# Where the residual's upper and lower rows start within 256 bytes, in a split-fp32 two-block kernel

## The chip, the cores and the metric

One core of one Trainium2 chip runs the whole program. The metric is the device time of one execution in microseconds (us). The kernel before took 2574.75 us, the median of three runs (2574.29 to 2575.72).

## The reference, cut to what matters

Two transformer blocks over 256 tokens of width 2048, the first one with 16 meta tokens in front. The parts whose matrix products the change touches:

```python
# first block
z = rmsnorm(h, norm2_w) @ mlp_w1                     # 2048 -> 8192
h = h + jnp.square(jax.nn.relu(z)) @ mlp_w2
# second block, x = the first one's output after its last norm
proj = x @ w_in            # DSA queries, latent, index, MoBA q/k/v and two gates
...                        # attention, merge, w_out, layer norm
y = swiglu(x, w_ffn_in, w_ffn_out)                   # 2048 -> 2 x 5632 -> 2048
```

Everything is fp32, and each product is made from upper and lower parts: x = x_hi + x_lo and w = w_hi + w_lo, all four in a rounded fp32 format (fp32r). Three of the four partial products are kept: w_hi·x_hi, w_hi·x_lo and w_lo·x_hi.

## The kernel before

The activations lie transposed in SBUF: 16 chunks of 128 features, feature on the partition, token along the row, an upper row of 256 tokens and a lower row of 256 tokens for each chunk. The weights (some 460 MB over the program) stream from HBM into four `raw` buffers on SP's queue. ScalarE rounds each piece of 1024 columns to `w_hi` (L1438), VectorE makes `w_lo` from what is left (L2091), and TensorE waits for a piece on the semaphore `lo_made`. That wait, the PSUM banks' `bank_free` and the source order of the program set the order of all work. Nothing is planned by a cost model.

There are three forms of product on TensorE:

- **wide** (L693, L694; `pair` with `wide=True`): the weight is stationary (128 x 128), and one matmul streams upper and lower row together, 512 columns; a second one streams the upper row against `w_lo`, 256 columns. Both add to one PSUM bank. It is used in the MLP's way up and in the second and third part of the FFN's way up, 1920 such pairs.
- **narrow** (L696, L697, L698; `pair` otherwise): three matmuls of 256 to 272 columns with the weight stationary: w_hi on the upper row, w_hi on the lower row, w_lo on the upper row.
- **broad** (L725, L726, L727; `broad_piece`): 128 tokens of the activation are stationary and 512 weight columns stream.

Each matmul loads its own stationary operand (LDWEIGHTS). A piece of weights covers four chunks, so four consecutive chunks are worked through before the next four: `EIGHTS` halves are the chunks 0 to 3, 4 to 7, 8 to 11 and 12 to 15. In some stretches other short matmuls (attention, transposes) are put between two pieces; the text calls them side steps.

Places within a row of SBUF are told here in words of 4 bytes, modulo 64 words (256 bytes). The buffer `x_rows` begins at word 0 by that count, `w_hi` and `w_lo` begin at word 0 too, and every weight block in them lies at word 0. In `x_rows` live three layouts in turn: `xa` (L166, chunks 576 words apart, from word 36, the lower row 284 words behind, so upper 36 and lower 0), `x_even` (L167, packed 512 words a chunk, from word 36, so upper and lower both at 36) and `x_held` (L168, packed, both at 60). The buffers xk, xh, xm and xf (L190 to L193) lie at 60, xb and xo at 56, and xd at 56, 8, 24, 40 for the upper rows and 0, 16, 32, 48 for the lower rows of four consecutive chunks.

`x_even` is written by `turned_high` (L1506, ScalarE) and `turned_low` (L2126, VectorE) for the norms n2T and nfT, and by `renorm_high` and `renorm` (L2030, L2904) for the FFN; it is read through `from_even` (L746) by the wide pairs, by the narrow products of the DSA, MoBA and gate projections, and by `held(x_even)` (L1210) as the stationary operand of the two MoBA value groups.

Of the kernel before, what the change touches and what calls it, by code (L numbers as in the profile page):

```python
# [5 lines left out]
F32 = mybir.dt.float32  # L6
F32R = mybir.dt.float32r
ACT = mybir.ActivationFunctionType
ALU = mybir.AluOpType
AX = mybir.AxisListType  # L10

P = 128
D = 2048
DC = D // P
SEQ = 256
# [32 lines left out]
PAIR = 576  # L48
LOW_AT = 284
EDGE = 4  # L50
EVEN = 36
# [12 lines left out]
V_LG, V_LB, V_IG, V_IB = 96, 144, 192, 193  # L64
# [78 lines left out]
def program(nc, A, out):  # L143
    ph, steps = plan()
    with ExitStack() as ctx:
# [18 lines left out]

        x_rows = sb("xa", [P, EVEN + DC * PAIR], F32R)
        xa = x_rows[:, EVEN:].rearrange("p (c n) -> p c n", c=DC)[:, :, 0:2 * LOW_AT].rearrange("p c (a n) -> p c a n", a=2)[:, :, :, 0:TOK]  # L166
        x_even = x_rows[:, EVEN:EVEN + DC * 2 * SEQ].rearrange("p (c a n) -> p c a n", c=DC, a=2)  # L167
        x_held = x_rows[:, HELD:HELD + DC * 2 * SEQ].rearrange("p (c a n) -> p c a n", c=DC, a=2)  # L168
        ht = sb("ht", [P, 2, D])
        k_mem = sb("k_mem", [P, H_MEM, SEQ])  # L170
# [3 lines left out]
        vec = sb("vec", [P, 194])  # L174
        ut = sb("ut", [P, 2, SEQ])
        rt = sb("rt", [P, 2, SEQ])
# [17 lines left out]
        xd = over("xd", [P, DC, 2, 264])  # L194
# [85 lines left out]
        mv = st[:, 48:52].rearrange("p (a b) -> p a b", a=2)  # L280
# [38 lines left out]
        re_sum, re_scaled, re_line, re_hi, re_lo, ff_half = sem("re_sum"), sem("re_scaled"), sem("re_line"), sem("re_hi"), sem("re_lo"), sem("ff_half")  # L319
# [37 lines left out]
        NORMED = {"n1": 0, "ckv": 6}  # L357
        HEADS = {"dsa": 0, "moba": H_DSA, "mem": H_DSA + H_MOBA}
        TURN_W = {"n2T": V_N2, "nfT": V_FIN, "l0T": V_LG, "l1T": V_LG + 16}
        TURN_TO = {"n2T": x_even, "nfT": x_even, "l0T": xd, "l1T": xa}  # L360

        def step_bank(key):
            n = steps[key]
            return ps[:, BANKS + n % BANKS, :]
# [282 lines left out]
        def _(pe):  # L647
# [19 lines left out]
            def pair(bs, bd, ts, td, rhs, n, blocks=EIGHTS, ready=None, one=False, between=None, wide=False):  # L667


                for bi, chunks in enumerate(blocks):  # L670
                    for half in range(2):
                        p = 2 * (bs + bi) + half
                        opens, closes = bi + half == 0, bi == len(blocks) - 1 and half == 1
                        if between is not None and p == 0:
                            pe.wait_ge(first_lo, 1)
                        else:
                            pe.wait_ge(lo_made, bd * 2 + (p + 1))
                        for u in range(1 if one else 2):
                            if opens:
                                open_tile(ts + u, td)  # L680
                            if opens and u == 1 and between is not None:
                                between()
                            o = tile_ps(ts + u, 2 * SEQ if wide else n)
                            for ci, c in enumerate(chunks[4 * half:4 * half + 4]):
                                if ready is not None and u == 0:
                                    ready(c)
                                w = slice(P * ci, P * ci + P) if one else slice(256 * ci + P * u, 256 * ci + P * u + P)
                                hi, lo = w_hi[:, p % CUT, w], w_lo[:, p % CUT, w]
                                x = rhs(c)
                                x_hi, x_lo = x[:, 0], x[:, 1]  # L690
                                if wide:

                                    nc.tensor.matmul(o, hi, x.rearrange("p a n -> p (a n)"), start=opens and ci == 0, stop=False)  # L693
                                    ins = nc.tensor.matmul(o[:, 0:SEQ], lo, x_hi, start=False, stop=closes and ci == 3)  # L694
                                    continue
                                nc.tensor.matmul(o, hi, x_hi, start=opens and ci == 0, stop=False)  # L696
                                nc.tensor.matmul(o, hi, x_lo, start=False, stop=False)  # L697
                                ins = nc.tensor.matmul(o, lo, x_hi, start=False, stop=closes and ci == 3)  # L698
                        ins.then_inc(piece_done, 1)
                        slot()  # L700
# [29 lines left out]
            def group(bs, bd, ts, td, lhs, fours=FOURS, ready=None, seed=None):  # L730

                for bi, chunks in enumerate(fours):
                    m = len(chunks) // 2
                    for half in range(2):
                        broad_piece(2 * (bs + bi) + half, bd * 2, ts, td, lhs, chunks[m * half:m * half + m],
                                    bi + half == 0, bi == len(fours) - 1 and half == 1, ready, seed)
                        slot()
# [6 lines left out]
                return lambda c: xa[:, c, :, 0:n]  # L744

            def from_even(c):  # L746
                return x_even[:, c]

            def from_xd(c):
                return xd[:, c, :, 0:LNC]  # L750
# [4 lines left out]
            def held(buf, c0=0):  # L755

                return lambda c, tb: (buf[:, c0 + c, 0, P * tb:P * tb + P], buf[:, c0 + c, 1, P * tb:P * tb + P])
# [449 lines left out]
            side[0] = dsa_side()  # L1207
            straight(ph["moba"], 0, 8, from_even, SEQ)
            for g in range(2):
                group(ph["mv"].b0 + 4 * g, 0, ph["mv"].t0 + 2 * g, 0, held(x_even))  # L1210
            finish()

            def moba_side():
# [204 lines left out]
        def _(act):  # L1418
# [18 lines left out]
            def copy(dst, src, **kw):  # L1437
                return nc.scalar.activation(dst, src, ACT.Copy, **kw)  # L1438
# [67 lines left out]
            def turned_high(name, s):  # L1506

                key = (name, s)
                act.wait_ge(step_done, steps[key] + 1)
                for i in range(2):  # L1510
                    c = 2 * s + i
                    w = TURN_W[name] + c
                    ins = copy(TURN_TO[name][:, c, 0, 0:SEQ], step_bank(key)[:, i * SEQ:(i + 1) * SEQ], scale=vec[:, w:w + 1])
                ins.then_inc(turned_hi, 1)

            def square_group(name, t0, g):
# [506 lines left out]
            def renorm_high():  # L2023

                for s in range(2 * DC):
                    yield from slots(renorm_slot(s) - renorm_slot(s - 1))
                    if s % 2:
                        c = s // 2
                        act.wait_ge(re_line, c + 1)
                        nc.scalar.activation(x_even[:, c, 0], rt[:, c % 2], ACT.Identity, bias=vec[:, V_LB + 16 + c:V_LB + 17 + c]).then_inc(re_hi, 1)  # L2030

            side[0] = renorm_high()
            ff_down(0)
# [20 lines left out]
        def _(dve):  # L2054
# [7 lines left out]
            V = nc.vector  # L2062
# [63 lines left out]
            def turned_low(name, s):  # L2126

                key = (name, s)
                dve.wait_ge(turned_hi, TURNED[name] + s + 1)
                for i in range(2):  # L2130
                    c = 2 * s + i
                    w = TURN_W[name] + c
                    to = TURN_TO[name]
                    ins = V.scalar_tensor_tensor(out=to[:, c, 1, 0:SEQ], in0=step_bank(key)[:, i * SEQ:(i + 1) * SEQ], scalar=vec[:, w:w + 1],
                                                 in1=to[:, c, 0, 0:SEQ].bitcast(F32), op0=ALU.mult, op1=ALU.subtract)
                taken(ins, key)

            def turns(name):
# [761 lines left out]
            def renorm():  # L2900

                def low(c):
                    dve.wait_ge(re_hi, c + 1)
                    V.scalar_tensor_tensor(out=x_even[:, c, 1], in0=rt[:, c % 2], scalar=vec[:, V_LB + 16 + c:V_LB + 17 + c],  # L2904
                                           in1=x_even[:, c, 0].bitcast(F32), op0=ALU.add, op1=ALU.subtract).then_inc(re_lo, 1)

                dve.wait_ge(piece_done, 2 * (f.b0 + 32))
                for s in range(2 * DC):
                    yield from slots(renorm_slot(s) - renorm_slot(s - 1))
                    c = s // 2  # L2910
                    x = rt[:, c % 2]
                    if s % 2:
                        dve.wait_ge(re_scaled, c + 1)
                        V.scalar_tensor_tensor(out=x, in0=rsb[:, 1], scalar=vec[:, V_LG + 16 + c:V_LG + 17 + c], in1=x,
                                               op0=ALU.mult, op1=ALU.add).then_inc(re_line, 1)
                        if c > 0:
                            low(c - 1)
                        continue
                    if c >= 2:
                        dve.wait_ge(re_lo, c - 1)  # L2920
                    V.tensor_tensor(x, xa[:, c, 0, 0:SEQ].bitcast(F32), xa[:, c, 1, 0:SEQ].bitcast(F32), ALU.add).then_inc(re_sum, 1)
                    dve.wait_ge(re_sum, c + 1)
                    V.tensor_tensor(x, x, rsb[:, 0], ALU.mult).then_inc(re_scaled, 1)
                yield
                low(DC - 1)
# [90 lines left out]
```

## Time and profile before

| | before |
|---|---|
| median of three runs | 2574.75 us |
| span of the profiled execution | 2573.8 us |
| TensorE busy with matmuls | 2555.9 us, 99% of the span |
| TensorE weight loads | 2297.6 us, 89% |
| VectorE busy | 1572.9 us, 61% |
| ScalarE busy | 1189.7 us, 46% |
| mean granted TensorE clock | 0.998 |
| DMA | 182 GB/s mean |

Matmuls overlap in the records (one begins while the one before still drains), so a matmul's own duration is not what it costs. What it costs in a stream is the distance from its start to the next start, called its pitch below. It can be worked out from a view of a stretch that lists how many matmuls touch the stretch: the last one or two of the stretch before still drain into it, so the pitch is (length of the stretch + mean duration of one) / count.

### The profile page before, as it was taken

The page shows a single profiled execution, that of the slowest core. Times are in us where ns is not written, and L with a number is a line of the kernel's source. Part 1 is how long each engine was busy: PE and PEld are TensorE (multiplying, and loading weights), DVE is VectorE, ACT ScalarE, POOL GpSimd, SP SyncE. Part 2 cuts the span into 40 slices and gives each one's busy share as a digit, 9 for nine tenths or more (in the row PEclk, how much of TensorE's full clock was granted, in tenths as well). Part 3 has the DMA queues.
Part 4 walks back from the last instruction along what each step waited for, and adds up shares of the span by engine and source line. Part 5 has one row for each costly group of instructions (what it writes and reads, how often), then busy time and mean ns, then how long its engine had stood idle before and what let it go on. Part 6 is the DMA issues. An engine that isn't in the chain of part 4 may idle for free.

```text
span 2573.8 us, 41371 instructions
## 1 busy us (share of the span) xinstructions
PE 2555.9 (99%) x15948; PEld 2297.6 (89%) x15948; DVE 1572.9 (61%) x2178; ACT 1189.7 (46%) x1609; POOL 27.9 (1%) x70
## 2 busy tenths in 40 slices
PE   9999999999999999999999999999999999999998
PEld 7999988888888888899999999988999888888886
DVE  5444856556556555565565566666876776656665
ACT  5543545434444344544444454444544445445442
POOL 1000000000000000000000000000000000000000
PEclk9999999999999999999999999999999999999999
DMA  7664556666555665574455565565576577567753
GB/s 251 179 180 130 165 181 180 196 196 186 190 184 191 196 195 186 173 224 154 131 165 170 160 200 183 186 213 161 150 205 180 189 196 191 189 186 186 195 196 114
DMA packets 467782, 468.80 MB, mean 182 GB/s; under 512 B 9246, under 2 KB 384142, under 8 KB 466862
## 3 DMA queue, kind: packets, MB, share of 16 engines
q1 hardware_dynamic: 465600, 459.31, 58.5%
q0 software_dynamic: 2064, 7.82, 0.9%
q8 instruction: 86, 1.41, 0.2%
q14 instruction: 32, 0.26, 0.0%
HBM read 464.93 MB, written 2.10 MB: 181 GB/s over the span
## 4 chain that ended last, share of the span: by engine, by line
PE 97%; DVE 1%; ACT 1%; DMA 0%; issue 0%; SPq 0%; DVEq 0%; ACTq 0%
PE ps L693 17%; PE ps L696 11%; PE ps L697 11%; PE ps L698 11%; PE ps L725 11%; PE ps L727 11%; PE ps L726 11%; PE ps L694 9%; PE ps L789 1%; DMA region<-in_mem 0%; PE ps L1130 0%; PE ps L1101 0%; DVE w_lo L2091 0%; PE ps L1137 0%; PE ps L1173 0%; PE ps L1006 0%
## 5 line engine op out<-in xcount | busy, mean ns | idle before, releaser
L2091 DVE TENSOR_TENSOR w_lo<-raw,w_hi 128x1024 fp32r<-128x1024 f32 (+1 forms) x867 | 1047.5, 1219 | 766.0 <-ACT w_hi L1438 764.5
L1438 ACT ACTIVATE w_hi<-raw 128x1024 fp32r<-128x1024 f32 (+1 forms) x869 | 902.1, 1051 | 909.4 <-PE ps L727 410.1
L693 PE MATMUL ps<-xa,w_hi 128*128 128x512 f32 x1920 | 666.0, 391 | 0.0
L696 PE MATMUL ps<-xa,w_hi 128*128 128x256 f32 (+2 forms) x2112 | 607.4, 288 | 0.0
L698 PE MATMUL ps<-xa,w_lo 128*128 128x256 f32 (+2 forms) x2112 | 595.0, 282 | 0.0
L697 PE MATMUL ps<-xa,w_hi 128*128 128x256 f32 (+2 forms) x2112 | 593.4, 281 | 0.0
L694 PE MATMUL ps<-xa,w_lo 128*128 128x256 f32 x1920 | 537.3, 280 | 0.0
L693 PEld LDWEIGHTS ps<-xa,w_hi 128*128 128x128 f32 x1920 | 360.1, 188 | 79.6
L697 PEld LDWEIGHTS ps<-xa,w_hi 128*128 128x128 f32 x2112 | 398.4, 189 | 2.0 <-issue 1.0
L696 PEld LDWEIGHTS ps<-xa,w_hi 128*128 128x128 f32 x2112 | 397.2, 188 | 3.2 <-issue 2.0
L698 PEld LDWEIGHTS ps<-xa,w_lo 128*128 128x128 f32 x2112 | 396.5, 188 | 0.0
L694 PEld LDWEIGHTS ps<-xa,w_lo 128*128 128x128 f32 x1920 | 360.6, 188 | 0.3
L725 PE MATMUL ps<-w_hi,xh 128*128 128x512 f32 x512 | 200.3, 391 | 0.0
L727 PE MATMUL ps<-w_hi,xh 128*128 128x512 f32 x512 | 199.8, 390 | 0.0
L726 PE MATMUL ps<-w_lo,xh 128*128 128x512 f32 x512 | 199.8, 390 | 0.0
L725 PE MATMUL ps<-w_hi,xf 128*128 128x512 f32 x368 | 143.8, 391 | 0.2 <-DVE xf L2763 0.2
L727 PE MATMUL ps<-w_hi,xf 128*128 128x512 f32 x368 | 143.5, 390 | 0.0
L726 PE MATMUL ps<-w_lo,xf 128*128 128x512 f32 x368 | 143.5, 390 | 0.0
L727 PEld LDWEIGHTS ps<-w_hi,xh 128*128 128x128 f32 x512 | 96.1, 188 | 20.8
L725 PEld LDWEIGHTS ps<-w_hi,xh 128*128 128x128 f32 x512 | 96.1, 188 | 20.5
L726 PEld LDWEIGHTS ps<-w_lo,xh 128*128 128x128 f32 x512 | 96.1, 188 | 20.3
L725 PEld LDWEIGHTS ps<-w_hi,xf 128*128 128x128 f32 x368 | 69.1, 188 | 15.3 <-issue 0.5
(364 smaller groups left out, 2537.0 us busy)
## 6 DMA issues: line engine op xcount, KB each, us to landing
raw<-in_mlp_w SPq DMA_DIRECT2D x128, 1024.0 KB
raw<-in_w_in SPq DMA_DIRECT2D x106, 1024.0 KB
raw<-in_w_ffn_in SPq DMA_DIRECT2D x176, 512.0 KB
raw<-in_w_ffn_out SPq DMA_DIRECT2D x44, 1024.0 KB
raw<-in_w_out SPq DMA_DIRECT2D x32, 1024.0 KB
raw<-in_w_o_dsa SPq DMA_DIRECT2D x8, 1024.0 KB
raw<-in_w_o_moba SPq DMA_DIRECT2D x8, 1024.0 KB
raw<-in_w_kv_mem SPq DMA_DIRECT2D x7, 1024.0 KB
```

Of the source, the lines that this page charges most:

```text
L693: nc.tensor.matmul(o, hi, x.rearrange("p a n -> p (a n)"), start=opens and ci == 0, stop=False)
L694: ins = nc.tensor.matmul(o[:, 0:SEQ], lo, x_hi, start=False, stop=closes and ci == 3)
L696: nc.tensor.matmul(o, hi, x_hi, start=opens and ci == 0, stop=False)
L697: nc.tensor.matmul(o, hi, x_lo, start=False, stop=False)
L698: ins = nc.tensor.matmul(o, lo, x_hi, start=False, stop=closes and ci == 3)
L725: nc.tensor.matmul(o, x_hi, hi, start=opens and ci == 0 and seed is None, stop=False)
L726: nc.tensor.matmul(o, x_hi, lo, start=False, stop=False)
L727: ins = nc.tensor.matmul(o, x_lo, hi, start=False, stop=closes and ci == len(chunks) - 1)
L789: ins = nc.tensor.transpose(b[:, i * SEQ + tb * P:i * SEQ + tb * P + P], ht[:, tb, (2 * s + i) * P:(2 * s + i + 1) * P], ident[:])
L1438: return nc.scalar.activation(dst, src, ACT.Copy, **kw)
L2091: V.tensor_tensor(w_lo[:, ps_ % CUT, 0:n], raw[:, bs % RAW, n * half:n * half + n], w_hi[:, ps_ % CUT, 0:n].bitcast(F32), ALU.subtract).th ...
```

## The change

The packed view `x_even` is replaced by a function `even(c)` that gives the upper and lower row of chunk c. Four groups of four chunks have a base, a distance from chunk to chunk, and a distance from upper to lower row of their own. Modulo 64 words the rows then start at:

| chunks | upper before | lower before | upper after | lower after | runs of the 512 columns after |
|---|---|---|---|---|---|
| 0 to 3 | 36 | 36 | 0 | 0 | one |
| 4 to 7 | 36 | 36 | 32 | 0 | two |
| 8 to 11 | 36 | 36 | 0 | 32 | two |
| 12 to 15 | 36 | 36 | 16 | 0 | two |

The wide matmul's moving operand becomes a pattern of two runs of 256 words, and its output is written as the same 512 consecutive words of a PSUM bank. No instruction, wait, DMA or number of elements changes.

```diff
-        x_even = x_rows[:, EVEN:EVEN + DC * 2 * SEQ].rearrange("p (c a n) -> p c a n", c=DC, a=2)
+        EVEN_AT = ((0, 512, 256), (2080, PAIR, 288), (4416, PAIR, 288), (6736, PAIR, 304))
+
+        def even(c):
+            base, chunk, part = EVEN_AT[c // 4]
+            at = base + c % 4 * chunk
+            return x_rows[:, at:at + 2 * part].rearrange("p (a n) -> p a n", a=2)[:, :, 0:SEQ]
...
-                                    nc.tensor.matmul(o, hi, x.rearrange("p a n -> p (a n)"), start=opens and ci == 0, stop=False)
+                                    nc.tensor.matmul(o.rearrange("p (a n) -> p a n", a=2), hi, x, start=opens and ci == 0, stop=False)
...
             def from_even(c):
-                return x_even[:, c]
+                return even(c)
...
-                group(ph["mv"].b0 + 4 * g, 0, ph["mv"].t0 + 2 * g, 0, held(x_even))
+                group(ph["mv"].b0 + 4 * g, 0, ph["mv"].t0 + 2 * g, 0, lambda c, tb: (even(c)[:, 0, P * tb:P * tb + P], even(c)[:, 1, P * tb:P * tb + P]))
```

The writers of the rows (`turned_high`, `turned_low`, `renorm_high`, `renorm`) write to `even(c)` in the same way.

## Rows read from the trace of the kernel before

**Rows 1.** The page's busy times: engine, us and share of the span, instructions.

```profile
PE   2555.9 (99%) x15948; PEld 2297.6 (89%) x15948; DVE 1572.9 (61%) x2178; ACT 1189.7 (46%) x1609; POOL 27.9 (1%) x70
```

**Rows 2.** The page's chain that ended last, by engine.

```profile
PE 97%; DVE 1%; ACT 1%; DMA 0%; issue 0%; SPq 0%; DVEq 0%; ACTq 0%
```

**Rows 3.** Waits of TensorE, longest in total first.

```profile
PE ps L1147 <- ACT region L1438: 2.0, 2, 1.8
...
PE ps L696 <- DVE w_lo L2091: 0.7, 1, 0.7
```

**Rows 4.** Groups by form, TensorE: count, busy us, mean ns, idle before.

```profile
L693 PE MATMUL ps<-xa,w_hi 128*128 128x512 f32 x1920 | 666.0, 391 | 0.0
L694 PE MATMUL ps<-xa,w_lo 128*128 128x256 f32 x1920 | 537.3, 280 | 0.0
```

**Rows 5.** The same for 1097 to 1578 us, the DSA, MoBA and gate stages.

```profile
L697 PE MATMUL ps<-xa,w_hi 128*128 128x256 f32 x1072 | 300.3, 280 | 0.0
...
L725 PE MATMUL ps<-w_hi,xa 128*128 128x512 f32 x64 | 25.9, 405 | 0.0
```

**Rows 6.** Stretches (us; busy by engine (xcount); PEclk; DMA; GB/s): broad, stationary 60.

```profile
480.00:560.00 80.00, 80.00 (x352) 65.72 (x351) 41.44 (x39) 32.25 (x32) 0.00 (x0) 1.00 0.60 188
...
2010.00:2030.00 20.00, 20.00 (x90) 16.54 (x89) 14.57 (x24) 9.03 (x12) 0.00 (x0) 1.00 0.47 160
```

**Rows 7.** Stretches of narrow products on `x_even`: upper and lower at 36, 256 columns.

```profile
1136.00:1166.00 30.00, 30.00 (x255) 30.00 (x254) 17.93 (x21) 11.03 (x11) 0.56 (x1) 1.00 0.67 212
1503.00:1577.00 74.00, 74.00 (x637) 74.00 (x636) 46.34 (x51) 36.12 (x43) 0.57 (x1) 1.00 0.63 201
```

**Rows 8.** Stretches of narrow products elsewhere: xb and xo; `xa` 258; `xa` 272; `xa` from word 52.

```profile
1580.00:1666.00 86.00, 86.00 (x729) 86.00 (x728) 58.70 (x89) 36.16 (x45) 0.00 (x0) 1.00 0.57 182
1838.00:2006.00 168.00, 168.00 (x1429) 168.00 (x1428) 124.25 (x210) 75.54 (x92) 1.54 (x3) 1.00 0.70 191
84.00:124.00 40.00, 40.00 (x322) 40.00 (x321) 20.06 (x17) 25.36 (x28) 0.00 (x0) 1.00 0.59 163
270.00:286.00 16.00, 16.00 (x137) 16.00 (x136) 15.79 (x25) 7.47 (x12) 0.00 (x0) 1.00 0.41 132
```

**Rows 9.** Stretches of wide pairs.

```profile
570.00:650.00 80.00, 80.00 (x464) 70.46 (x463) 50.10 (x71) 39.26 (x57) 0.00 (x0) 1.00 0.60 184
2300.00:2470.00 170.00, 170.00 (x983) 149.68 (x982) 104.37 (x137) 84.92 (x122) 0.00 (x0) 1.00 0.70 186
```

**Rows 10.** In order of time (start us, us), broad with `x_even` stationary: first and last of twelve.

```profile
1334.16 0.39 PE L725 MATMUL ps<-w_hi,xa 128*128 128x512 f32 x1
...
1336.73 0.40 PE L727 MATMUL ps<-w_hi,xa 128*128 128x512 f32 x1
```

**Rows 11.** In order of time, narrow on xd: two starts twelve matmuls apart.

```profile
1786.62 0.28 PE L697 MATMUL ps<-xd,w_hi 128*128 128x258 f32 x1
...
1788.06 0.28 PE L697 MATMUL ps<-xd,w_hi 128*128 128x258 f32 x1
```

**Rows 12.** In order of time, merged, unrounded fp32, 512 columns: one run, then four runs.

```profile
252.88 1.45 PE L995 MATMUL ps<-region,ones 128*128 128x512 f32 x3
...
1248.45 1.88 PE L1183 MATMUL ps<-region 128*128 128x512 f32 x4
```

**Rows 13.** Groups by form: the one with four runs, mean ns of one.

```profile
L1183 PE MATMUL ps<-region 128*128 128x512 f32 x16 | 7.2, 592 | 0.0
```

**Rows 14.** VectorE's instructions on the rows: count, duration ns min/median/max, first and last start.

```profile
L2134 DVE SCALAR_TENSOR_TENSOR xa<-ps,vec,xa x48: 473/476/486, 333.7 to 1835.6; 128x256 fp32r<-128x256 f32 x48
...
L2904 DVE SCALAR_TENSOR_TENSOR xa<-rt,vec,xa x16: 476/478/482, 2020.7 to 2097.5; 128x256 fp32r<-128x256 f32 x16
```

More of the change, by code:

```diff
@@ L359, in program @@
         TURN_W = {"n2T": V_N2, "nfT": V_FIN, "l0T": V_LG, "l1T": V_LG + 16}
-        TURN_TO = {"n2T": x_even, "nfT": x_even, "l0T": xd, "l1T": xa}
+        TURN_TO = {"n2T": even, "nfT": even, "l0T": lambda c: xd[:, c], "l1T": lambda c: xa[:, c]}
         def step_bank(key):
@@ L1512, in turned_high @@
                     w = TURN_W[name] + c
-                    ins = copy(TURN_TO[name][:, c, 0, 0:SEQ], step_bank(key)[:, i * SEQ:(i + 1) * SEQ], scale=vec[:, w:w + 1])
+                    ins = copy(TURN_TO[name](c)[:, 0, 0:SEQ], step_bank(key)[:, i * SEQ:(i + 1) * SEQ], scale=vec[:, w:w + 1])
                 ins.then_inc(turned_hi, 1)
@@ L2029, in renorm_high @@
                         act.wait_ge(re_line, c + 1)
-                        nc.scalar.activation(x_even[:, c, 0], rt[:, c % 2], ACT.Identity, bias=vec[:, V_LB + 16 + c:V_LB + 17 + c]).then_inc(re_hi, 1)
+                        nc.scalar.activation(even(c)[:, 0], rt[:, c % 2], ACT.Identity, bias=vec[:, V_LB + 16 + c:V_LB + 17 + c]).then_inc(re_hi, 1)
             side[0] = renorm_high()
@@ L2132, in turned_low @@
                     w = TURN_W[name] + c
-                    to = TURN_TO[name]
-                    ins = V.scalar_tensor_tensor(out=to[:, c, 1, 0:SEQ], in0=step_bank(key)[:, i * SEQ:(i + 1) * SEQ], scalar=vec[:, w:w + 1],
-                                                 in1=to[:, c, 0, 0:SEQ].bitcast(F32), op0=ALU.mult, op1=ALU.subtract)
+                    to = TURN_TO[name](c)
+                    ins = V.scalar_tensor_tensor(out=to[:, 1, 0:SEQ], in0=step_bank(key)[:, i * SEQ:(i + 1) * SEQ], scalar=vec[:, w:w + 1],
+                                                 in1=to[:, 0, 0:SEQ].bitcast(F32), op0=ALU.mult, op1=ALU.subtract)
                 taken(ins, key)
@@ L2903, in low @@
                     dve.wait_ge(re_hi, c + 1)
-                    V.scalar_tensor_tensor(out=x_even[:, c, 1], in0=rt[:, c % 2], scalar=vec[:, V_LB + 16 + c:V_LB + 17 + c],
-                                           in1=x_even[:, c, 0].bitcast(F32), op0=ALU.add, op1=ALU.subtract).then_inc(re_lo, 1)
+                    V.scalar_tensor_tensor(out=even(c)[:, 1], in0=rt[:, c % 2], scalar=vec[:, V_LB + 16 + c:V_LB + 17 + c],
+                                           in1=even(c)[:, 0].bitcast(F32), op0=ALU.add, op1=ALU.subtract).then_inc(re_lo, 1)
                 dve.wait_ge(piece_done, 2 * (f.b0 + 32))
```

## The prediction

> **What bounds the kernel now.** I read the page's busy times first: TensorE has matmuls in flight for 2555.9 of 2573.8 us, 99% [rows 1]. The chain that ended last lies on TensorE for 97% [rows 2]. Its waits are small: the longest in total is 2.0 us, and for a weight piece it waited once for 0.7 us [rows 3]. So neither VectorE (61%) nor the weight stream sets the end, and only what TensorE's own stream costs counts. The granted clock is 1.00 in every stretch used here [rows 6 to 9], the 2.4 GHz level, so the clock gives nothing and takes nothing.
>
> The second step is the pitch, start to start, against the pure streaming time of N columns (N / 2.4 GHz: 213.3 ns for 512, 106.7 for 256). It is (length + mean duration) / count of a stretch.
> - Broad, weights moving from word 0, stationary at 60: (80 + 0.39)/352 = 228.4 ns, and (20 + 0.39)/90 = 226.6 ns [rows 6]. That is 13 to 15 ns over.
> - Narrow on `x_even`, both rows at 36: (30 + 0.28)/255 = 118.7 ns between side steps and (74 + 0.28)/637 = 116.6 ns in the loop without them [rows 7]. That is 10 to 12 ns over. The same form at the same places has two levels, so the place is not all that decides.
> - Wide pair: (80 + 0.335)/464 = 173.1 and (170 + 0.335)/983 = 173.3 ns a matmul [rows 9], 346.6 ns a pair with the second; 320 is streaming, 27 over.
>
> So some 7 to 10% of TensorE's time is neither streaming nor waiting, and the change can only act on this part.
>
> **Does place matter at all?** The two value groups of MoBA are broad with the stationary rows at 36. From the first to the last of twelve: (1336.73 - 1334.16)/11 = 233.6 ns [rows 10], 5.2 ns more than the 228.4 with the stationary at 60 [rows 6], all else alike. This is the only place where one form is seen at two places of one operand without another difference that I can name, and it shows that place can be worth 5 ns a matmul. The Trainium skill, "TensorE: Matmul & The Clock Gate", section "What happens when you issue a matmul", says that TensorE has two independent SBUF read ports, so that a weight load takes no bandwidth from a running matmul. By that rule the stationary's place should be worth nothing and the sum below would be 2574.75 less nothing; the trace does not agree, with 5.2 ns.
>
> **Part by part.** Affected are 1920 wide pairs [rows 4], 3 x 1072 = 3216 narrow matmuls and 3 x 64 = 192 broad ones [rows 5]. In the code 576 of the narrow ones (six gate pairs of 96) are in the loop at 116.6 ns; the other 2640 lie between side steps and I give them the 118.7.
>
> *Narrow.* After, three of four chunk groups have upper and lower rows at different places. Rows of that kind are `xa` (36 and 0): (168 + 0.28)/1429 = 117.8 ns for 258 columns, 10.3 over streaming's 107.5, although it holds its stretches beside VectorE's busiest work; `xa` with 272 columns: (40 + 0.29)/322 = 125.1, 11.8 over 113.3; `xa` from 52 and 16, 256 columns: (16 + 0.28)/137 = 118.8, 12.1 over [rows 8]; and xd, where the places change with each chunk: (1788.06 - 1786.62)/12 = 120.0, 12.5 over 107.5 [rows 11]. For equal places at a multiple of 8 words there are xb and xo at 56: (86 + 0.28)/729 = 118.4, 11.7 over [rows 8]. I take the 10.3 of the first, since it is the one long stretch in which only upper and lower differ and the place holds from chunk to chunk, as it does within each new group. Narrow becomes 106.7 + 10.3 = 117.0 ns: 2640 x (117.0 - 118.7) = -4.5 us, 576 x (117.0 - 116.6) = +0.2 us, together -4.3. Bounds: all at 116.6 gives -5.5; all at xd's excess, 106.7 + 12.5 = 119.2, gives 2640 x 0.5 + 576 x 2.6 = +2.8.
>
> *Wide.* The 512-column product starts at 0, 32, 0 or 16 in place of 36. The nearest row for 512 fp32r columns from word 0 is the broad one, 228.4 or 226.6; I take the 228.4, which most stretches show. With the 117.0 of its narrow partner a pair is 345.4, against 346.6: 1920 x -1.2 = -2.3 us. Bounds: 226.6 + 116.6 = 343.2 gives -6.5 us; above, see the rival with two runs.
>
> *Two runs.* In 1440 of the 1920 products (12 of 16 chunks) the columns come in two runs. No fp32r row has that. Unrounded fp32 at 512 columns has four runs against one: with 0.592 us for the last one's duration [rows 13], (1.45 - 0.592)/2 and (1.88 - 0.592)/3 are both 0.429 us a start [rows 12]. The breaks are free there, but that form streams at half the rate (512 columns in 0.43 us), so a break has time to hide. The other end is that a break costs what a new matmul costs over streaming. I take nothing for it, with that row, and keep the other end.
>
> *MoBA values.* Here the rows are stationary, and go from 36 to 0, 32, 0, 16 (upper) and 0, 0, 32, 0 (lower). I take the 228.4 of the good place: 192 x -5.2 = -1.0 us; if none is better, 0, and as much worse again, +1.0.
>
> *The writers.* ScalarE and VectorE write the same 256 elements in as many instructions; VectorE's take 473 to 486 ns over all places they write to [rows 14], so place does nothing to them. They stay beside TensorE's stream, which waited 0.7 us in all for the pieces VectorE makes [rows 3]. If one of them lengthened by 50 ns, VectorE's idle 39% [rows 1] covers it.
>
> Sum: -4.3 - 2.3 - 1.0 = -7.6 us. On the profiled execution's own time 2573.8 becomes 2566.2; the median of the runs lies 1 us above that span, so 2567 us is the forecast. The time from outside the span doesn't change.
>
> **Rivals.**
> *Nothing measurable.* The two levels at one place, 118.7 and 116.6 [rows 7], differ by more than most places do from one another. If the level hangs on what interrupted the stream before, and not on where rows lie, the narrow products keep their mean, the wide ones too, and only the MoBA values may give 1.0: 2574 us. For it speaks that all narrow excesses lie between 10 and 12.5 ns whatever the place; against it the 5.2 ns of the stationary rows. The Trainium skill, "Advanced Engine Details and Errata", section "Memory Cachelines", gives SBUF lines of 16 bytes and lets only a change of line cost something. All places here, before and after, are multiples of 16 bytes, so by that rule nothing changes either; the trace's 5.2 ns, between two such places, does not agree with it.
>
> *Slower: a break within a product costs a start.* At full rate the second run begins like a matmul of its own. A wide pair is then three starts of 256 columns. With all places now at multiples of 8 words, I price each at xb's 118.4 [rows 8]: 355.2 ns against 346.6, +8.6 x 1440 = +12.4 us. The 480 unbroken pairs are 228.4 + 118.4 = 346.8, +0.1; narrow at 118.4 gives 2640 x -0.3 + 576 x 1.8 = +0.2; MoBA values -1.0. Together +11.7: 2586 us. It decides the sign from a break price of 8.9 ns on, if the rest comes out as forecast (-7.6 + 1.44 x 8.9 = +5.2), and from 4.1 ns on if the narrow rows gain nothing (-0.7 + 1.44 x 4.1 = +5.2). For it speaks that the whole excess behaves like a cost per start (10 to 12 at 256, 13 to 15 at 512); against it the four-run row.
>
> *It does not do what it says.* Every operand keeps its count, and the places follow from the diff; the first group stays one run. What may fail is only that the different places are not what the 10.3 ns of `xa` come from: its 258 columns or the loop may be. That is the first rival's case.
>
> **How the numbers follow.** A measurement of this kernel tells about 0.2% from no change, that is 5.1 us; over 7248 affected starts it is 0.7 ns a start. Forecast (faster, about 2567): 0.40. Nothing measurable (2570 to 2580): 0.34. Slower (2580 and up): 0.26. The forecast's own range is 2574.75 - 5.5 - 6.5 - 1.0 = 2562 up to 2569.6. With the case of both signs taken in, the range runs from 2560 (a little below all lower bounds together, since the lowest excess need not have been seen) to 2586, the price of the slower rival.
>
> **What would show each step.** Right: in the changed kernel 570 to 650 us counts about 466 or more in place of 464 and a wide pair is near 345 ns; narrow between side steps is 117.0; MoBA values are 228; the FFN's first part on `xa`, which is untouched, stays 117.8. If the wide stretches lengthen while narrow ones do not, and the more so in the three groups with two runs, a break costs something. If the levels merely swap among stretches, the first rival holds. Wrong at its root would be a new wait of TensorE or another engine's durations changed. The forecast is wrong if multiples of 16 words are bad for moving rows that stream beside weights at word 0: no row shows both at the same place in both rows.

## The result and the profile after

The changed kernel took 2579.36 us in the median of 15 runs, the kernel before 2574.68 us beside it: a ratio of 1.0019 with a 95% interval of 1.0011 to 1.0026. It is slower by 4.7 us, clear of noise, though just short of the 0.2% that I had called measurable. The forecast was 2567 us.

The first views of the changed kernel are as before. In order: the busy times, TensorE's longest wait, and the groups by form (its lines lie five further down: L698, L699 are the wide pair, L701 to L703 narrow, L730 to L732 broad). The chain that ended last lies on TensorE for 96%, before for 97%.

```profile
PE   2559.3 (99%) x15948; PEld 2296.8 (89%) x15948; DVE 1573.1 (61%) x2178; ACT 1189.8 (46%) x1609; POOL 28.4 (1%) x70
```

```profile
PE ps L1152 <- ACT region L1443: 2.2, 3, 1.8
```

```profile
L698 PE MATMUL ps<-xa,w_hi 128*128 128x512 f32 x1920 | 669.0, 394 | 0.0
L699 PE MATMUL ps<-xa,w_lo 128*128 128x256 f32 x1920 | 534.5, 278 | 0.0
```

Against [rows 1, 3, 4]: the same counts of instructions, no wait of TensorE longer by more than 0.2 us, VectorE and ScalarE within 0.2 us. TensorE alone is busy 3.4 us longer, in a span that is 3.7 us longer (2577.5 against 2573.8), and the granted clock is 1.00 in every stretch used here. The stretches, with the same columns as [rows 6] and the same formula for the pitch, (length + mean duration) / count:

```profile
480.00:560.00 80.00, 80.00 (x352) 65.74 (x351) 41.45 (x39) 32.37 (x32) 0.00 (x0) 1.00 0.61 187
...
570.00:650.00 80.00, 80.00 (x461) 69.81 (x461) 50.30 (x71) 38.67 (x58) 0.00 (x0) 1.00 0.60 184
1510.00:1570.00 60.00, 60.00 (x508) 60.00 (x507) 38.91 (x43) 29.82 (x35) 0.57 (x1) 1.00 0.61 200
1840.00:2000.00 160.00, 160.00 (x1361) 160.00 (x1360) 118.33 (x202) 71.55 (x87) 1.54 (x3) 1.00 0.72 194
2310.00:2470.00 160.00, 160.00 (x921) 139.65 (x920) 97.98 (x132) 80.11 (x117) 0.00 (x0) 1.00 0.71 189
```

The untouched stages count exactly as before: broad 352, as in [rows 6], and the 258-column stage at (160 + 0.28)/1361 = 117.8 ns, as in [rows 8]. The wide pairs are at 2 x (160 + 0.335)/921 = 348.2 ns, against 346.6 of [rows 9], and the narrow products in the loop at (60 + 0.28)/508 = 118.7 ns, against 116.6 of [rows 7].

How steady this is shows in the starts of stages. First start of the second long wide stage and of the broad stage behind it, then of the gate stage and the one behind it, in order of time, the kernel before:

```profile
1383.88 0.28 PE L696 MATMUL ps<-xa,w_hi 128*128 128x256 f32 x1
...
1577.80 0.28 PE L696 MATMUL ps<-xb,w_hi 128*128 128x256 f32 x1
...
2296.28 0.40 PE L693 MATMUL ps<-xa,w_hi 128*128 128x512 f32 x1
...
2473.79 0.39 PE L725 MATMUL ps<-w_hi,xf 128*128 128x512 f32 x1
```

and the changed kernel:

```profile
1385.77 0.28 PE L701 MATMUL ps<-xa,w_hi 128*128 128x256 f32 x1
...
1581.46 0.28 PE L701 MATMUL ps<-xb,w_hi 128*128 128x256 f32 x1
...
2299.25 0.39 PE L698 MATMUL ps<-xa,w_hi 128*128 128x512 f32 x1
...
2477.53 0.39 PE L730 MATMUL ps<-w_hi,xf 128*128 128x512 f32 x1
```

The gate stage grew from 193.92 to 195.69 us, the wide stage from 177.51 to 178.28. In this way every stage can be subtracted, and most untouched ones repeat to 0.01 us (each wide stage of 88.75 us, for one, grew to 89.16):

| stage (lengths from first start to first start) | before | after | difference |
|---|---|---|---|
| six wide stages together | 666.5 | 669.5 | +3.02 |
| narrow, DSA and MoBA | 236.74 | 237.42 | +0.67 |
| narrow, gates | 193.92 | 195.69 | +1.76 |
| MoBA values | 49.71 | 49.45 | -0.27 |
| 258-column stage | 183.57 | 183.57 | 0.00 |

These make +5.2 us. The span differs by 3.7 only, chiefly because the short xd stage in front of the 258-column one took 34.25 us in the execution before and 33.03 in this one; the start of the program and two short stages make up the rest. No place in the xd stage was touched: in the profiled executions of all kernels below it takes 33.0 us or 34.3 to 34.6, without regard to what was changed. The kernel before, too, has its fifteen times in two bunches, near 2574.3 and near 2575.6 us.

Within a stage the four chunk groups have pitches of their own. First starts of five consecutive pieces in the gate loop, 24 narrow matmuls apart, the first at chunk 0:

```profile
1547.26 0.28 PE L701 MATMUL ps<-xa,w_hi 128*128 128x256 f32 x1
...
1550.13 0.28 PE L701 MATMUL ps<-xa,w_hi 128*128 128x256 f32 x1
...
1552.98 0.28 PE L701 MATMUL ps<-xa,w_hi 128*128 128x256 f32 x1
...
1555.81 0.28 PE L701 MATMUL ps<-xa,w_hi 128*128 128x256 f32 x1
...
1558.66 0.28 PE L701 MATMUL ps<-xa,w_hi 128*128 128x256 f32 x1
```

2.87, 2.85, 2.83 and 2.85 us over 24: 119.6 ns at 0/0, 118.8 at 32/0, 117.9 at 0/32, 118.8 at 16/0 (upper/lower). Wide pairs, averaged in the same way over all pieces without side steps: 348.3, 347.6, 350.5, 346.6. The group that is best as narrow, 0/32, is worst as wide. Of the wide numbers only that one, 350.5, stands well clear: in the kernel before, where all chunks have the same places, the pieces of a wide stage already rotate through 345.4, 347.1 and 347.5 ns, with 346.7 as their mean.

### The profile page after: what moved, and what is told of

It reads as the page before. It is cut to its first block, busy times and chain, and to the rows that moved or that the text cites. A ratio compares the mean times of both kernels' runs of the same rounds, so it can differ in the third digit from the quotient of the medians.

```text
span 2577.5 us, 41371 instructions
## 1 busy us (share of the span) xinstructions
PE 2559.3 (99%) x15948; PEld 2296.8 (89%) x15948; DVE 1573.1 (61%) x2178; ACT 1189.8 (46%) x1609; POOL 28.4 (1%) x70
## 4 chain that ended last, share of the span: by engine, by line
PE 96%; DVE 1%; DMA 1%; ACT 1%; issue 0%; SPq 0%; DVEq 0%; ACTq 0%
PE ps L698 17%; PE ps L701 11%; PE ps L702 11%; PE ps L703 11%; PE ps L730 11%; PE ps L732 11%; PE ps L731 11%; PE ps L699 9%; DMA raw<-in_w_kv_mem 1%; PE ps L794 1%; PE ps L1106 0%; PE ps L1135 0%; DVE w_lo L2096 0%; PE ps L1178 0%; PE ps L1011 0%; PE ps L1142 0%
## 5 line engine op out<-in xcount | busy, mean ns | idle before, releaser
L698 PE MATMUL ps<-xa,w_hi 128*128 128x512 f32 x1920 | 669.0, 394 | 0.0
L701 PE MATMUL ps<-xa,w_hi 128*128 128x256 f32 (+2 forms) x2112 | 608.7, 288 | 0.0
L703 PE MATMUL ps<-xa,w_lo 128*128 128x256 f32 (+2 forms) x2112 | 596.5, 282 | 0.0
L699 PE MATMUL ps<-xa,w_lo 128*128 128x256 f32 x1920 | 534.5, 278 | 0.0
L698 PEld LDWEIGHTS ps<-xa,w_hi 128*128 128x128 f32 x1920 | 360.3, 188 | 85.1
L701 PEld LDWEIGHTS ps<-xa,w_hi 128*128 128x128 f32 x2112 | 398.6, 189 | 3.2 <-issue 2.0
L703 PEld LDWEIGHTS ps<-xa,w_lo 128*128 128x128 f32 x2112 | 397.6, 188 | 0.0
L699 PEld LDWEIGHTS ps<-xa,w_lo 128*128 128x128 f32 x1920 | 360.8, 188 | 0.3
L730 PE MATMUL ps<-w_hi,xh 128*128 128x512 f32 x512 | 200.3, 391 | 0.0
L732 PE MATMUL ps<-w_hi,xh 128*128 128x512 f32 x512 | 199.9, 390 | 0.0
L730 PE MATMUL ps<-w_hi,xf 128*128 128x512 f32 x368 | 143.9, 391 | 0.2 <-DVE xf L2768 0.2
L732 PE MATMUL ps<-w_hi,xf 128*128 128x512 f32 x368 | 143.6, 390 | 0.0
L732 PEld LDWEIGHTS ps<-w_hi,xh 128*128 128x128 f32 x512 | 96.1, 188 | 20.7
L730 PEld LDWEIGHTS ps<-w_hi,xh 128*128 128x128 f32 x512 | 96.1, 188 | 20.6
L730 PEld LDWEIGHTS ps<-w_hi,xf 128*128 128x128 f32 x368 | 69.1, 188 | 15.3 <-issue 0.5
```

The lines of the kernel that those rows point to most:

```text
L698: nc.tensor.matmul(o.rearrange("p (a n) -> p a n", a=2), hi, x, start=opens and ci == 0, stop=False)
L730: nc.tensor.matmul(o, x_hi, hi, start=opens and ci == 0 and seed is None, stop=False)
L732: ins = nc.tensor.matmul(o, x_lo, hi, start=False, stop=closes and ci == len(chunks) - 1)
```

## The experiments

All windows below are the same stretches, with the columns of [rows 6]. Places are written upper/lower in words modulo 64. The pitches of all kernels, in ns (wide: a pair, from the stages without side steps; narrow: the gate loop, from piece to piece). Times with an interval in the text are medians of 4 to 15 runs; e4, e5, e7, e8, e9, e10 and e12 were run once each, so that their stage lengths tell more than their times:

| kernel | places | wide pair | narrow | time, us |
|---|---|---|---|---|
| before | 36/36 | 346.7 | 116.7 | 2574.7 |
| changed | four | 348.2 | 118.7 | 2579.4 |
| e1_gap36 | 36/36, gap | 346.7 | 116.7 | 2577.9 |
| e2_zero | 0/0 | 353.3 (first stage 346.7) | 120.0 | 2588.6 |
| e3_36_0 | 36/0 | 346.7 or 353.3 by stage | 115.6 | 2573.4 |
| e4_shift16, e5_shift8 | 36/36, all moved | 346.7 | 116.7 | 2574.1 both |
| e6_split | 36/36 wide, 36/0 narrow | 346.7 | 115.6 | 2570.2 |
| e7_4_4 | 4/4 | 346.7 | 118.7 | 2575.5 |
| e8_reversed | four, reversed | 347.9 | 118.7 | 2580.6 |
| e9_4_32 | 4/32 | 350.0 | 116.7 | 2575.0 |
| e10_0_28 | 0/28 | 350.0, 351.7 or 346.7 by stage | 118.9 | 2582.6 |
| e11_narrow_only | four, narrow only | 346.7 | 118.7 | 2576.5 |
| e12_0_32 | 0/32 | 350.0 | 117.8 | 2577.1 |

My theory after the result was that the places themselves decide and a break within a product is free; the rival was the slower one of the prediction, a break that costs.

**e1_gap36**, the break alone.

```diff
-        EVEN_AT = ((0, 512, 256), (2080, PAIR, 288), (4416, PAIR, 288), (6736, PAIR, 304))
+        EVEN_AT = ((36, 576, 320), (2340, 576, 320), (4644, 576, 320), (6948, 576, 320))
```

(`x_rows` is 64 words longer for it.)

> Both rows of every chunk stay at word 36 as in the kernel before, but with 64 words between them, so that the 512-column product reads two runs at unchanged places: the break alone. If places decide and a break is free: wide pairs 346.7 ns, narrow products 116.7 in the loop and about 118.4 between side steps, time 2574.7 us, no change. If the break is what costs: the changed kernel's wide pairs are 1.6 ns longer in the mean with breaks in 12 of 16 chunks, so 2.1 ns a break, 348.8 ns a pair and +4 us here, with the narrow products unchanged.

```profile
1510.00:1570.00 60.00, 60.00 (x517) 60.00 (x516) 39.65 (x46) 31.05 (x38) 0.57 (x1) 1.00 0.64 206
1840.00:2000.00 160.00, 160.00 (x1340) 160.00 (x1339) 116.34 (x193) 71.72 (x86) 1.54 (x3) 1.00 0.71 191
2310.00:2470.00 160.00, 160.00 (x925) 140.99 (x924) 98.37 (x133) 80.85 (x118) 0.00 (x0) 1.00 0.71 188
```

925 and 517 matmuls in the stretches are 346.7 and 116.6 ns: breaks in all 1920 products, with the output written as two runs of 256 words too, cost nothing; every stage that reads these rows, wide, narrow and broad, has its old length to 0.01 us. The rival is out. The rows of a chunk also lie up to 1024 words from where they were, always by a multiple of 64, and that made no difference either. Yet the kernel took 2577.93 us (1.0012, 1.0002 to 1.0021): the 258-column stage on `xa`, which neither the places nor the break touch, went from 117.8 to (160 + 0.28)/1340 = 119.6 ns, 2.8 us. It has the same places, instructions and order, so a stage can settle on more than one pitch. I had not expected that of an untouched stage. It is no chance of one execution: none of the ten times lies below 2576.93 us, none of the 19 of the kernel before beside them above 2576.01. In all other kernels here the stage has its old length to 0.01 us, although the xd stage ahead of it varied there too. So it comes with this build, in which the buffers behind `x_rows` lie 64 words further; why they should matter is open. Four earlier stages on `xa` moved with it, by -0.25 to +0.27 us.

**e2_zero**, the first group's places for all chunks.

```diff
+        EVEN_AT = ((0, 512, 256), (2048, 512, 256), (4096, 512, 256), (6144, 512, 256))
```

> All chunks packed with both rows at word 0, one run: the first group of the change for all 16 chunks. If places decide: as group 0 of the changed kernel, wide pairs 348.3 ns (+1.6 x 1920 = +3.1 us), narrow 119.7 in the loop (+3.0 x 576 = +1.7 us) and 120.0 between side steps (+1.6 x 2640 = +4.2 us), MoBA values 229.5 (-0.7 us), together about +8.3, 2583 us. If breaks are what the wide pairs pay for, and group 0 only inherits from its neighbours: wide pairs back at 346.7, and the rest +5, 2580 us.

```profile
570.00:650.00 80.00, 80.00 (x455) 69.38 (x454) 49.30 (x71) 38.38 (x56) 0.00 (x0) 1.00 0.60 182
1510.00:1570.00 60.00, 60.00 (x502) 60.00 (x501) 37.87 (x43) 29.80 (x35) 0.57 (x1) 1.00 0.63 203
...
2310.00:2470.00 160.00, 160.00 (x907) 138.67 (x906) 95.36 (x126) 78.79 (x113) 0.00 (x0) 1.00 0.70 184
```

The one unbroken place is the worst of all: 2588.55 us (1.0052, 1.0035 to 1.0069). Narrow 60.28/502 = 120.1, near the 119.7 to 120.0 expected; wide 2 x 160.335/907 = 353.6, five more than group 0 had within the mixture, which neither branch of the expectation had, so the time is 5.6 us above the higher one. The first of the six wide stages still ran at 346.7 with the very same operands. So both levels exist at 0/0, and the change had been spared the upper one. The stage of the MoBA values took 48.83 us against 49.71, 4.6 ns a matmul less: 228.7, near the 228.4 of the broad stages with the stationary at 60. Three untouched broad stages behind wide ones at the upper level were 0.5 to 0.6 us shorter.

**e3_36_0**, the places of the row that carried my forecast.

```diff
+        EVEN_AT = ((36, 576, 284), (2340, 576, 284), (4644, 576, 284), (6948, 576, 284))
```

> All chunks with the upper row at 36 and the lower at 0, the places of the untouched 258-column stage, whose 10.3 ns over streaming carried my forecast. If that excess belongs to the places: narrow at 256 columns 117.0 ns everywhere (-1.4 x 2640 + 0.3 x 576 = -3.4 us). If it belongs to the 258 columns: narrow near 118.8, as the 256-column stage at 52 and 16 has it, +1 to +2 us. Wide pairs are open: 346.7 if the upper row's place decides, 347.6 to 350.5 if unequal places cost as in the groups at 32/0 and 0/32 of the changed kernel.

```profile
570.00:650.00 80.00, 80.00 (x463) 69.86 (x462) 49.88 (x72) 39.45 (x57) 0.00 (x0) 1.00 0.60 183
748.00:828.00 80.00, 80.00 (x455) 69.50 (x454) 49.77 (x71) 38.46 (x57) 0.00 (x0) 1.00 0.58 179
...
1510.00:1570.00 60.00, 60.00 (x522) 60.00 (x521) 40.32 (x45) 29.86 (x35) 0.57 (x1) 1.00 0.65 208
...
2110.00:2220.00 110.00, 110.00 (x624) 95.48 (x623) 66.03 (x89) 53.89 (x79) 0.00 (x0) 1.00 0.71 190
2310.00:2470.00 160.00, 160.00 (x925) 139.72 (x925) 98.46 (x129) 79.97 (x114) 0.00 (x0) 1.00 0.72 192
```

Narrow is 60.28/522 = 115.5 ns, better than the 117.0 that I had worked out, and the two narrow stages shrank by 2.58 and 2.70 us. The wide stages stand at one of two levels: 347.0 at 570 us, 353.1 at 748, 353.6 at 2110, 346.7 at 2310. The time, 2573.42 us, is not told from the kernel before (0.9993, 0.9984 to 1.0003). The narrow stages gain 5.3 us, the wide ones lose 4.2.

**e4_shift16 and e5_shift8**, everything moved together.

```diff
+        sb("shift", [P, 16])
         w_hi = sb("w_hi", [P, CUT, PIECE], F32R)
```

(8 in place of 16 in the other.)

> The kernel before with 16 unused words ahead of the weight buffers, so that weights and activations all lie 16 words further and keep their distance from one another. If the distance between what streams and what is loaded decides: every stage as before to within 0.1 us, 2574.7 us. If the place within 256 bytes itself decides: the stages change by 0.5 to 4 us each, as the groups of the changed kernel differ from one another.

> The kernel before with 8 unused words ahead of weights and activations. All distances between them stay, but nothing keeps its place modulo 16 words. If the distance between what streams and what is loaded is all that counts: every stage as before to within 0.1 us, as with 16 words. If the place modulo 64 bytes counts: wide pairs or narrow products leave 346.7 and 116.7.

The 16-word and then the 8-word kernel:

```profile
1510.00:1570.00 60.00, 60.00 (x517) 60.00 (x516) 39.65 (x46) 31.30 (x38) 0.57 (x1) 1.00 0.63 205
1840.00:2000.00 160.00, 160.00 (x1360) 160.00 (x1360) 117.49 (x199) 72.57 (x88) 1.54 (x3) 1.00 0.71 192
...
2310.00:2470.00 160.00, 160.00 (x925) 141.01 (x924) 99.32 (x129) 80.13 (x115) 0.00 (x0) 1.00 0.70 188
```

```profile
1510.00:1570.00 60.00, 60.00 (x517) 60.00 (x516) 39.67 (x46) 31.24 (x38) 0.57 (x1) 1.00 0.64 206
1580.00:1666.00 86.00, 86.00 (x729) 86.00 (x728) 58.67 (x89) 36.16 (x46) 0.00 (x0) 1.00 0.57 183
...
2310.00:2470.00 160.00, 160.00 (x925) 140.99 (x924) 99.32 (x129) 80.12 (x115) 0.00 (x0) 1.00 0.71 188
```

Every stage that reads `x_even` kept its length to 0.01 us, and all others from 70 us on to 0.1 us, the varying xd stage left out, though nothing kept its place modulo 64 words, nor, with 8 words, modulo 16. So the place within 256 bytes by itself is not what decides here. The stage of xb and xo [rows 8] shows it best: with 8 words added, its rows go from 56/56 to 0/0, and it stays at (86 + 0.28)/729 = 118.4 ns, while rows at 0/0 beside weights that stay at 0 took 120.0 in e2_zero. What counts, as far as these two shifts reach, is how far what streams lies from what is being loaded. That moving the rows alone by 8 or 16 words would change them was not run.

**e6_split**, each form at the places where it ran best.

```diff
+        WIDE_AT, NARROW_AT = (36, 512, 256), (36, PAIR, 284)
...
-        TURN_TO = {"n2T": even, "nfT": even, ...
+        TURN_TO = {"n2T": even, "nfT": apart, ...
```

(`apart(c)` is `even(c)` at NARROW_AT; the DSA, MoBA and gate products read it.)

> Wide stages at 36/36 packed as before, narrow stages and MoBA values at 36/0 with chunks 576 words apart, each where its own stage ran best. If a stage's pitch comes from its own places: wide 346.7 ns, narrow 115.6 to 115.8, so (115.8 - 118.4) x 2640 + (115.6 - 116.7) x 576 = -7.5 us by pitches, of which the stage lengths with 36/0 everywhere showed -5.3; time 2569 us. If the level of a stage is inherited from what ran before it: one of the two FFN wide stages or the 258-column stage goes to its other level, which costs 2.5 to 3.4 us, 2572 us.

```profile
570.00:650.00 80.00, 80.00 (x463) 70.45 (x462) 50.24 (x71) 39.10 (x57) 0.00 (x0) 1.00 0.61 184
...
1510.00:1570.00 60.00, 60.00 (x521) 60.00 (x521) 39.80 (x44) 29.38 (x36) 0.57 (x1) 1.00 0.66 210
1840.00:2000.00 160.00, 160.00 (x1360) 160.00 (x1360) 118.16 (x197) 72.21 (x87) 1.55 (x3) 1.00 0.71 191
2110.00:2220.00 110.00, 110.00 (x637) 96.88 (x636) 67.58 (x90) 55.09 (x80) 0.00 (x0) 1.00 0.71 191
```

2570.16 us against 2575.25 beside it, 0.998 (0.9971 to 0.9989): 5.1 us faster than the kernel before, and the fastest of all. Narrow 60.28/521 = 115.7, wide 2 x 110.335/637 = 346.4; no stage went to another level. The two narrow stages gave 2.58 and 2.70 us, the MoBA values 0.22.

**e7_4_4 and e9_4_32**, 32 words away from 36/36 and 36/0.

```diff
+        EVEN_AT = ((4, 512, 256), (2052, 512, 256), (4100, 512, 256), (6148, 512, 256))
...
+        EVEN_AT = ((4, 576, 284), (2308, 576, 284), (4612, 576, 284), (6916, 576, 284))
```

> Both rows of every chunk at word 4, packed, 32 words before the places of the kernel before, while the weights stay at 0. If the pattern repeats every 32 words or less: wide 346.7, narrow 116.7 in the loop, MoBA values 233.3, all as before, 2574 us. If it repeats every 64: other values, near what the places 0/0 and 32/0 of the changed kernel gave, narrow 118.7 to 120.0 and wide 348 to 353, +4 to +14 us.

> Upper rows at 4, lower rows at 32: the 36/0 of the best narrow stage, moved by 32 words against the weights. If the pattern repeats every 32 words: narrow 115.6 in the loop, and wide 346.7 or 353.3 by stage, as at 36/0, 2571 to 2573 us. If every 64: narrow elsewhere, 117 to 120, by the places at hand.

e7_4_4, then e9_4_32:

```profile
1510.00:1570.00 60.00, 60.00 (x508) 60.00 (x507) 39.12 (x44) 31.23 (x38) 0.57 (x1) 1.00 0.61 198
...
2310.00:2470.00 160.00, 160.00 (x925) 142.83 (x924) 99.21 (x130) 81.25 (x116) 0.00 (x0) 1.00 0.70 185
```

```profile
1510.00:1570.00 60.00, 60.00 (x517) 60.00 (x516) 39.90 (x44) 31.23 (x38) 0.57 (x1) 1.00 0.60 196
...
2310.00:2470.00 160.00, 160.00 (x915) 140.11 (x915) 98.46 (x129) 79.17 (x114) 0.00 (x0) 1.00 0.70 186
```

Neither expectation holds cleanly. At 4/4 the wide pairs are as at 36/36 and the two narrow stages together 0.2 us shorter, but the loop is at 118.7 in place of 116.7 ns and the gate stage's stretches between side steps at 117.2 in place of 118.4: the levels look exchanged. At 4/32 the loop is at 116.6 where 36/0 has 115.5, so that the gate stage gave 1.40 us against 2.70, though the DSA and MoBA stage gave as much as there (2.71 against 2.58), and wide is 2 x 160.335/915 = 350.5 (350.0 from piece to piece) in all stages, a level that 36/0 never showed. So 32 words is not the period; 64 is one as far as e1_gap36 shows it, at 36/36.

**e8_reversed**, the four places in the opposite order of groups.

```diff
+        EVEN_AT = ((16, PAIR, 304), (2304, PAIR, 288), (4576, PAIR, 288), (6912, 512, 256))
```

> The changed kernel with its four places given to the chunk groups in reverse: chunks 0 to 3 at 16/0, 4 to 7 at 0/32, 8 to 11 at 32/0, 12 to 15 at 0/0. If the place makes a group's pitch: narrow in the loop 118.8, 117.8, 118.7, 119.7 for chunk groups 0 to 3, wide 346.6, 350.5, 347.6, 348.3. If a group's pitch depends on the group it follows: the narrow order holds within 0.5 ns, but the wide numbers move by a nanosecond or more, their mean too. The time of the changed kernel, 2579 us, in the first case.

Narrow in the loop, chunks 0 to 3 first: 119.0, 117.3, 119.6, 119.2; wide: 347.5, 350.0, 347.1, 347.3. As narrow, 0/32 is best again, but the worst is now 32/0; each is within 0.9 ns of before. As wide, 0/32 stays the worst, while the three others moved by 0.5 to 1.0, which is no more than the pieces differ at equal places. The mean of a wide pair hardly moved: 347.9 against 348.2. So 0/32 keeps its rank in both forms, and neither branch of the expectation fits the other three. What a group costs in the mixture isn't what its places cost alone: 0/0 as wide took 347.3 ns here and 348.3 in the change, but 353.3 in e2_zero.

**e10_0_28**, the same distance between the rows, elsewhere.

```diff
+        EVEN_AT = ((0, 576, 284), (2304, 576, 284), (4608, 576, 284), (6912, 576, 284))
```

> Upper rows at 0, lower at 28: the same distance between the rows as at 36/0, but both moved by 36 words against the weights. If the distance between upper and lower row makes the pitch: narrow 115.6 in the loop. If the distance of each to the stationary operand at word 0 does: narrow near the 119.7 to 120.0 of 0/0, two of three matmuls being the same as there, so 118 to 120, +2 to +6 us from the narrow stages, and wide pairs at 346.7 or 353.3.

```profile
570.00:650.00 80.00, 80.00 (x457) 69.75 (x456) 48.73 (x70) 39.16 (x57) 0.00 (x0) 1.00 0.60 184
...
1510.00:1570.00 60.00, 60.00 (x507) 60.00 (x506) 38.90 (x43) 29.85 (x35) 0.57 (x1) 1.00 0.63 206
```

60.28/507 = 118.9 ns narrow, not 115.6: the distance between upper and lower row is not what made 36/0 good. The narrow stages grew by 0.71 and 2.37 us, as the second branch had it. Its wide half missed: the first stage ran at 350.0, three at 351.7 (2 x 80.335/457 = 351.6 in the stretch shown) and only two at the 346.7 expected, 5.3 us more in all.

**e11_narrow_only**, the change in the narrow stages alone.

```diff
-        TURN_TO = {"n2T": even, "nfT": even, ...
+        TURN_TO = {"n2T": even, "nfT": apart, ...
```

(`even` packed at 36, `apart` at the change's four places.)

> The change's four places only where the narrow products and the MoBA values read them; the wide stages stay at 36/36. If the stages add up without touching one another: the two narrow stretches +0.7 and +1.8 us, MoBA values -0.3 us, wide stages 0.00, together +2.2 us, 2577 us, and the missing 3.0 us are the wide pairs'. If stages hand their pattern on: some wide or 258-column stage moves too.

```profile
1510.00:1570.00 60.00, 60.00 (x508) 60.00 (x507) 39.46 (x45) 29.82 (x37) 0.57 (x1) 1.00 0.63 209
...
2310.00:2470.00 160.00, 160.00 (x925) 140.90 (x924) 99.06 (x130) 81.28 (x116) 0.00 (x0) 1.00 0.69 184
```

2576.45 us, 1.0009 (0.9999 to 1.0018), 2.1 us over the kernel beside it; the total alone would not tell it from no change. Stage by stage it is +0.67, +1.76 and -0.27, the same hundredths as in the change, and the wide stages are back at their old lengths. So the narrow half acts alone, and the 3.0 us of the wide stages are the other half of the change.

**e12_0_32**, the best narrow and worst wide place for all chunks.

```diff
+        EVEN_AT = ((0, 576, 288), (2304, 576, 288), (4608, 576, 288), (6912, 576, 288))
```

> All 16 chunks at 0/32, the places of chunks 8 to 11 in the changed kernel, where the wide pair was worst (350.5 ns) and the narrow product best (117.4 between side steps, 117.8 in the loop). If a group's pitch is its places' own: wide 350.5 in all stages, +3.8 x 1920 = +7.3 us, narrow 117.4 and 117.8, -2.5 + 0.7 us, together 2580 us. If the mixture makes it: the wide stages sit at one of the uniform levels seen so far (346.7, 350.0, 351.7, 353.3) and the narrow ones leave 117.4 to 117.8 by over 0.5 ns.

```profile
1510.00:1570.00 60.00, 60.00 (x512) 60.00 (x511) 39.09 (x46) 30.65 (x37) 0.57 (x1) 1.00 0.64 206
...
2310.00:2470.00 160.00, 160.00 (x915) 139.66 (x915) 97.86 (x131) 80.29 (x115) 0.00 (x0) 1.00 0.69 184
```

Narrow 60.28/512 = 117.7 and wide 350.5 by the window (350.0 from piece to piece) in every stage: for these places what the group showed in the mixture, to half a nanosecond. The wide stages cost 6.4 us together (expected 7.3); the narrow ones gave 0.7 (expected 1.8), the MoBA values 0.3, and three untouched broad stages sat at their lower level and were 0.5 to 0.6 us shorter each: 2577.1 us instead of 2580, and the untouched stages hide a part of the loss.

## Why the prediction was wrong

- **What bounds the kernel, and on what the change acts**: right. Of TensorE's stages only the affected ones changed by more than 0.16 us, the varying xd stage left out. VectorE's writes to the rows took 473 to 485 ns (before 473 to 486), ScalarE's for the FFN 508 to 512 as before, and waits and clock stayed.
- **Narrow, 117.0 ns forecast, 118.7 in the loop and 118.9 between side steps measured.** This is the step that failed first. I took the 10.3 ns over streaming of the 258-column stage for a property of rows that differ, and gave it to three new pairs of places. e3_36_0 shows that the excess does belong to its places, 36/0, and is even smaller at 256 columns (115.6 - 106.7 = 8.9 ns), though the 258-column row itself isn't fixed: in e1_gap36 it stood at 119.6, 12.1 over. The change's own unequal places, and 0/28 and 4/32 with all chunks at them, spread from 116.7 to 118.9, so unequal rows as such do not bring it. Forecast -4.3 us, measured +2.4. The loop, where the kernel before had its lower level, lost most: 2.1 ns a matmul, 1.2 us of the 2.4. The rows of xd and of 52/16 that I set aside, at 12.1 to 12.5 over, were the nearer ones.
- **Wide, 345.4 ns forecast, 348.2 measured.** I priced 512 columns from word 0 with the broad product, whose stationary rows lie at 60. Here the stationary weights lie at 0. By e4 and e5 it is the distance between the two that counts, so the row was not the same case; e2_zero shows the true one for 0/0, 346.7 or 353.3, and e12_0_32 the one for 0/32, 350.0. Within a pair the starts show which product it was: from the start of the 512-column one to that of its partner it takes 232.1 ns in the mean (229.6 before, 228.4 forecast), from there to the next pair 116.2 (117.1 before, 117.0 forecast). Forecast -2.3 us, measured +3.0.
- **Two runs, nothing forecast**: right, and shown at full streaming rate by e1_gap36. With it falls the mechanism of the slower rival, which priced a break at 8.6 ns; the kernel became slower without it.
- **MoBA values, -1.0 us forecast, -0.27 measured.** Only chunks at 0/0 came near 228 (230 in the change, 228.7 in e2_zero); those at 0/32 took 231.5, and 16/0 and 32/0 stayed at 233. The stationary's place does act, as I had it, but that all new places were as good as 60 had no row behind it; a quarter came.
- **The rival that nothing measurable happens** was the nearest by time, but for a reason half right. The pitch does have levels at one place, and a wide stage takes one within its first pieces (e2_zero, e3_36_0), but which levels there are follows from the places (350.0 at 0/32 in all stages, 346.7 or 353.3 at 0/0).
- The range, 2560 to 2586, holds the 2579.4 by its width, not by its sum: the two large terms, -6.6 us together, came as +5.4. The sign was wrong. The chance for a kernel at 2580 us and up was the smallest of the three, 0.26, and the time fell just inside the class called nothing measurable, though it is slower clear of noise.
- The Trainium skill's statement of two independent read ports ("TensorE: Matmul & The Clock Gate", section "What happens when you issue a matmul") was set against 5.2 ns. The experiments go further against its conclusion, that a load takes nothing from the running matmul: the rows' place beside weights that stay moves the narrow pitch by up to 4.4 ns (115.6 to 120.0), and moving both together by 8 or 16 words by nothing. No run shows where the two operands meet.

## What to carry to other kernels

When TensorE is 99% busy with products like these (fp32r, a load for each matmul) and its pitch exceeds columns over clock, the distance in SBUF between what streams and what is being loaded, modulo 256 bytes, is a parameter: the places tried differ by 2% as wide (346.7 to 353.3 ns) and by 4% as narrow (115.6 to 120.0). Each form of product wants its own: measure it in that form with that stationary operand, do not carry it over from another. e6_split, which does so, is 0.2% faster than the kernel before. Subtract stage by stage by first starts, since most of these repeat to 0.01 us where the total spreads over 2 us, and look at untouched stages too, for they may switch level and hide or feign an effect of some microseconds. A gap of 64 words between two runs of 256 cost nothing, so it can be used to put rows where they run best.

## What the hardware showed that I had not expected

- With all chunks at the same places, pitches sit at a few sharp levels: 346.7, 350.0, 351.7 and 353.3 ns for a wide pair, 226.7 and 228.3 ns for the untouched broad product. The same instructions on the same places can run at two of them, and a wide stage keeps its level from its first pieces to its end (89 to 178 us).
- Moving weights and activations together by 8 or 16 words changes a stage on `x_even` by 0.01 us at most; moving the activations alone by 36 changes a wide pair by up to 6.6 ns.
- An untouched stage took 2.8 us longer (117.8 to 119.6 ns a matmul) in a kernel whose only differences lay elsewhere. Why a stage takes one level and not the other was not settled.
